# A block triangular inverse on four TensorE quadrants with other work between its levels, and expert slot weights carried as columns of a matmul

### Which function is being tuned?

```python
a_mat = jnp.einsum('nbhik,nbhjk->nbhij', kb, kc) * decay * strict
sol = lax.linalg.triangular_solve(a_mat + jnp.eye(C), rhs, left_side=True,
                                  lower=True, unit_diagonal=True)      # DeltaNet, C = 64
S = S * w_t + (S @ -kk_t) * (kk_t * a_t) + v_t * k_t                    # RWKV-7, token by token
h = rmsnorm(x, lp['norm2']) * (1.0 + sc2) + sh2
x = x + g2 * (routed(h) + shared(h))    # routed: top 8 of 64 experts, each row of weight ew:
y = swiglu(x[tok_b], w_gu[e], w_down[e]); out = zeros.at[row_tok].add(y * row_w[:, None])
```

### What does the change do?

Three things change. In `solve`, the old inverse is no longer subtracted into an identity on DVE: products with the identity matrix add it in PSUM, DVE only masks X (with a bf16 mask that holds the sign), and ACT copies both the new inverse and its transpose, which TensorE now makes by four 128 x 128 transposes for each group and level (`turn_pairs`). The matmuls of a level cover all four 64 x 64 quadrants. Second, work that stood before each solve is placed between its levels (`fill` on TensorE, `prepare` on DVE, and the like on ACT): query-key products, state products, the low-rank gates and key norms for DeltaNet, and the `PK` pairs, state products and right-hand sides for RWKV. GpSimd's masks are gone. Third, in the expert loop `weigh` and the DVE product for it are gone: each expert's token weights, split into three bf16 parts, are extra columns of the identity that the one-hot matrix is turned with; that matmul (134 columns in place of 128) moves behind `combine`, and ACT sums the three parts.

```diff
+def fillers(l, kind, k):
+    if kind == "gdn":
+        return [[(("qk", g), "V") for g in range(2)],
+                [(("kS", 1), "A"), (("qS", 1), "A")],
+                [(("half", l + 1, 0, 1), "V")] * bool(ahead_parts(l)) +
+                [((s, g), "A") for g in range(2) for s in ("wdT", "gdT")],
+                [((s, g), "V") for g in range(2) for s in ("wpre", "apre")],
+                [(("rgate", g), "A") for g in range(2)] + [(("modT", l + 1, 0), "V")] * bool(ahead_parts(l))][k]
+    return [[(("PK", 0, d, e), "V") for d in range(2) for e in range(2)],
+            [(("PK", 1, d, e), "V") for d in range(2) for e in range(2)],
+            [(("cc", 1), "A"), (("S0T", 1), "V")] + [(("RS", e), "A") for e in range(2)],
+            [(("R", 0), "A")],
+            [(("R", 1, e), "A") for e in range(2)]][k]
+
...
+                QUADRANTS = [(0, 0), (1, 1), (0, 1), (1, 0)]
...
+                    def to_heads(g, k):
+                        out = [tile(l, ("X", kind, g, k, b)) for b in range(2)]
+                        if k == 0:
+                            pe.wait_ge(at_ready, l * 4 + (2 * ki + g + 1))
+                        else:
+                            need(l, ("Y", kind, g, k - 1, 1))
+                        for q in range(4):
+                            for b, e in QUADRANTS:
+                                d, h = q // 2, 2 * (q % 2) + e
+                                ins = pe.matmul(out[b][half(e), 64 * q:64 * q + 64], AT[g][half(b), d, h, half(b)],
+                                                Tm[g][half(b), d, h, :] if k else eye[half(b), :], start=True, stop=True,
+                                                skip_group_check=True)
+                                if q == 3 and b != e:
+                                    ins.then_inc(filled, 1)
+
+                    def turn_pairs(g, k):
+                        b = tile(l, ("TT", kind, g, k))
+                        need(l, ("Y", kind, g, k, 1))
+                        pe.nop().then_inc(narrow_turns, 1)
+                        for q in range(4):
+                            d, h = q // 2, 2 * (q % 2)
+                            last = pe.transpose(b[:, 128 * q:128 * q + 128],
+                                                Tm[g][:, d, h:h + 2, :].rearrange("p h n -> p (h n)"), ident)
+                        last.then_inc(filled, 1)
+                        pe.nop().then_inc(narrow_turns, 1)
+
+                    def to_blocks(g, k):
+                        out = [tile(l, ("Y", kind, g, k, e)) for e in range(2)]
+                        if k:
+                            need(l, ("TT", kind, g, k - 1))
+                        for q in range(4):
+                            for e, b in QUADRANTS:
+                                pe.matmul(out[e][half(b), 64 * q:64 * q + 64],
+                                          Tt[g][half(e), q, b, :] if k else eye[half(e), :], eye[half(e), :],
+                                          start=q == 0, stop=False, skip_group_check=True)
+                        need(l, ("X", kind, g, k, 1))
+                        for q in range(4):
+                            for e, b in QUADRANTS:
+                                ins = pe.matmul(out[e][half(b), 64 * q:64 * q + 64],
+                                                Tt[g][half(e), q, b, :] if k else eye[half(e), :], Z[g][half(e), b, q, :],
+                                                start=False, stop=True, skip_group_check=True)
+                                if q == 3 and e != b:
+                                    ins.then_inc(filled, 1)
+
+                    def last_level(g):
+                        out = [tile(l, ("YT", kind, g, e)) for e in range(2)]
+                        need(l, ("TT", kind, g, LEVELS - 2))
+                        for q in range(4):
+                            for e, b in QUADRANTS:
+                                pe.matmul(out[e][half(b), 64 * q:64 * q + 64], eye[half(e), :], Tt[g][half(e), q, b, :],
+                                          start=q == 0, stop=False, skip_group_check=True)
+                        need(l, ("X", kind, g, LEVELS - 1, 1))
+                        for q in range(4):
+                            for e, b in QUADRANTS:
+                                ins = pe.matmul(out[e][half(b), 64 * q:64 * q + 64], Z[g][half(e), b, q, :],
+                                                Tt[g][half(e), q, b, :], start=False, stop=True, skip_group_check=True)
+                                if q == 3 and e != b:
+                                    ins.then_inc(filled, 1)
+
+                    for k in range(LEVELS):
+                        for g in range(2):
+                            to_heads(g, k)
+                            if k:
+                                turn_pairs(g, k - 1)
+                        if k < LEVELS - 1:
+                            for g in range(2):
+                                to_blocks(g, k)
+                            fill(k)
+                    for g in range(2):
+                        last_level(g)
...
-                    for k in range(1, LEVELS):
-                        for g in range(2):
-                            out = [tile(l, ("X", kind, g, k, b)) for b in range(2)]
-                            pe.wait_ge(lm_ready, 2 * LEVELS * (2 * l + ki) + (2 * k + g + 1))
-                            need(l, ("T1", kind, g, 1) if k == 1 else ("Y", kind, g, k - 1, 1))
-                            blocks(out, Lm[k % 2][g], Tm[g])
-                        for g in range(2):
-                            if k < LEVELS - 1:
-                                out = [tile(l, ("Y", kind, g, k, b)) for b in range(2)]
-                                need(l, ("X", kind, g, k, 1))
-                                if k > 1:
-                                    need(l, ("YT", kind, g, k - 1, 0))
-                                    need(l, ("YT", kind, g, k - 1, 1))
-                                blocks(out, TT[g], XX[g])
-                            out = [tile(l, ("YT", kind, g, k, b)) for b in range(2)]
-                            if k == LEVELS - 1:
-                                need(l, ("X", kind, g, k, 1))
-                                need(l, ("YT", kind, g, k - 1, 0))
-                                need(l, ("YT", kind, g, k - 1, 1))
-                            blocks(out, XX[g], TT[g])
...
+                def gdn_fill(k):
+                    if k == 0:
+                        for g in range(2):
+                            key_products("qk", g, 0)
+                    elif k == 1:
+                        pe.wait_ge(state_in, l * 32 + 32)
...
-                solve(0)
+                    key_products("kk", g, 1)
+                solve(0, gdn_fill)
...
+                def rwkv_fill(k):
+                    if k < 2:
+                        for d in range(2):
+                            key_pairs("PK", KTh, k, d)
...
-                    pe.wait_ge(w_ready, n + 1)
...
                     for f in range(2):
-                        pe.transpose(P[:, tb, 128 * f:128 * f + 128], act_[i][:, 128 * f:128 * f + 128], ident)
+                        last = pe.transpose(P[:, tb, 128 * f:128 * f + 128], act_[i][:, 128 * f:128 * f + 128], ident)
+                    last.then_inc(t_full, 1)
+
+                def turn_onehot(i, n, free=None):
+
+                    pe.wait_ge(oh_ready, n + 1)
+                    if free is not None:
+                        pe.wait_ge(t_ready, free)
+                    pe.nop().then_inc(narrow_turns, 1)
                     for g in range(2):
-                        last = mm(P[:, tb, 256 + 128 * g:384 + 128 * g], oh[i][:, g, :], identb, True, True)
-                    last.then_inc(t_full, 1)
-
-                def weigh(i, n):
-
-                    for g in range(2):
-                        last = pe.matmul(P[:, gb, 0:1], ow[i][:, g, :], cst("ones")[:, 0:1], start=g == 0, stop=g == 1,
-                                         skip_group_check=True)
+                        last = mm(turned_oh[:, g, :], oh[i][:, g, :], identw[:, i, g, 0:TURNED], True, True)
                     last.then_inc(w_full, 1)
...
                     turn(u, n, None if first and u == 0 else n)
-                    if not (final and u == 1):
-                        weigh(1 - u, n + 1)
                     if not (first and u == 0):
                         combine(1 - u, n - 1)
+                    if not (final and u == 1):
+                        turn_onehot(1 - u, n + 1, n + 1)
                     down_proj(u, n, s0, [l * DOWN_LAYER[s] + 16 * (it + 1) + 16 * (s == 3) for s in (s0, s0 + 1)],
...
+                def updated(kind, k):
+                    for g in range(2):
+                        dst = Tm[g].rearrange("p d (q e) n -> p e (d q) n", e=2)
+                        for e in range(2):
+                            name = ("Y", kind, g, k, e)
```

(108 more changed lines are left out.)

450 lines of the change are left out of this document (225 added, 225 removed).

### Where does the old version spend its time?

The page is one execution under the profiler, slowest core; times in us unless marked ns, Lnnn a source line. Parts: engine busy times, 40 slices in busy tenths (PEclk is TensorE's granted clock), DMA queues, the critical chain, the costliest instruction groups (busy, mean ns, idle before and its releaser), DMA issues.

```text
span 1915.7 us, 35317 instructions
## 1 busy us (share of the span) xinstructions
PE 1744.4 (91%) x14178; PEld 1014.0 (53%) x14178; DVE 638.7 (33%) x1291; ACT 479.1 (25%) x1031; POOL 289.8 (15%) x368
## 2 busy tenths in 40 slices
PE   5999778889999999999869997797899999999995
PEld 2456668545555555555434566684555555555552
DVE  1154775342222222222122556853422222222222
ACT  1134544231111111111122345342311111111111
POOL 0000505038500000000000014140584000000000
PEclk8999889889999999999989998898899999999998
DMA  9986200357999999999567730004499999999991
GB/s 383 332 254 264 90 4 4 118 198 305 404 395 391 404 394 394 393 390 397 231 250 277 250 144 3 4 3 155 194 360 406 386 401 391 394 402 392 400 388 47
DMA packets 98733, 526.29 MB, mean 275 GB/s; under 512 B 12752, under 2 KB 23592, under 8 KB 41672
## 3 DMA queue, kind: packets, MB, share of 16 engines
q1 hardware_dynamic: 81024, 505.51, 66.9%
q10 hardware_dynamic: 17608, 19.36, 3.4%
HBM read 515.14 MB, written 1.90 MB: 270 GB/s over the span
## 4 chain that ended last, share of the span: by engine, by line
PE 82%; DVE 9%; ACT 2%; issue 2%; DMA 2%; DVEq 1%; PEldq 0%; ACTq 0%; SPq 0%; PEld 0%
PE P L1313 23%; PE P L757 17%; PE P L1349 12%; PE P L1295 9%; PE P L1361 6%; PE P L968 6%; DVE W L1885 2%; DVE PR L1885 2%; PE P L1333 1%; DVE ring L1885 1%; DMA ring<-in_ada_w 1%; PE P L797 1%; PE P L1278 1%; DMA ring<-in_w_in 1%; DVE small L1885 1%
## 5 line engine op out<-in xcount | busy, mean ns | idle before, releaser
L1313 PE MATMUL P<-ring,PR 128*64 128x512 f32 x2080 | 457.6, 592 | 2.1 <-DVE PR L2426 1.4
L1313 PEld LDWEIGHTS P<-ring,PR 128*64 128x64 f32 x2080 | 151.4, 137 | 295.3 <-issue 295.3
L757 PE MATMUL P<-ring,hT 128*128 128x512 f32 (+2 forms) x640 | 254.0, 557 | 7.3 <-ACT hT L1485 2.6
L1349 PE MATMUL P<-W,z 128*64 128x512 f32 x1040 | 237.5, 598 | 2.3 <-ACT z L1804 2.3
L1885 DVE TENSOR_TENSOR y_parts<-P,y_parts 128x512 fp32r<-128x512 f32 x130 | 83.8, 686 | 342.0 <-ACT y_parts L1813 342.0
L757 PEld LDWEIGHTS P<-ring,hT 128*128 128x128 f32 x640 | 117.6, 193 | 139.5 <-issue 126.2
L1295 PE MATMUL P<-z,PR 128*128 128x128 bf16 x2080 | 178.2, 219 | 1.0 <-DVE z L1885 1.0
L1295 PEld LDWEIGHTS P<-z,PR 128*128 128x128 bf16 x2080 | 135.6, 98 | 53.1 <-issue 53.1
L2430 DVE SCALAR_TENSOR_TENSOR PR<-P,small,PR 128x256 f32<-128x256 f32 x65 | 43.3, 666 | 356.4 <-ACT PR L1799 356.4
L1813 ACT ACTIVATE y_parts<-P 128x512 fp32r<-128x512 f32 x130 | 70.5, 595 | 324.8 <-PE P L1349 324.8
L1361 PE MATMUL P<-y_parts,onehot_turned 128*128 128x512 f32 x520 | 139.8, 412 | 6.3 <-DVE y_parts L1885 6.3
(11 more groups left out here) (383 smaller groups left out, 1986.9 us busy)
## 6 DMA issues: line engine op xcount, KB each, us to landing
ring<-in_moe_w_gu SPq DMA_DIRECT2D x130, 2048.0 KB, 10.6
W<-in_moe_w_down SPq DMA_DIRECT2D x130, 1024.0 KB, 9.4
ring<-in_ada_w SPq DMA_DIRECT2D x24, 2048.0 KB, 11.7
ring<-in_w_in SPq DMA_DIRECT2D x20, 1024.0 KB, 14.0
ring<-in_w_out SPq DMA_DIRECT2D x4, 2048.0 KB, 9.9
W<-z ACTq DMA_DIRECT2D x16, 336.0 KB, 8.2
ring<-in_shared_w_gu SPq DMA_DIRECT2D x2, 2048.0 KB, 8.4
ring<-in_w_in SPq DMA_DIRECT2D x4, 672.0 KB, 7.0
```

What stands on the lines that cost most here:

```text
L757: return pe.matmul(out, lhsT, rhs, start=start, stop=stop)
L1313: last = pe.matmul(P[64 * s:64 * s + 64, gb, :], xe[i][:, k, 64 * s:64 * s + 64], v3(ring[s0 + s][:, :], KD)[:, k, :], start=k == 0, stop= ...
L1349: last = pe.matmul(P[64 * s:64 * s + 64, xy[h], :], aeT[i][:, f, 64 * s:64 * s + 64], down[s0 + s][:, f, 512 * h:512 * h + 512], start=f = ...
```

### How fast was the old version?

| | |
|---|---|
| time, median of 3 runs | 1925.45 us (1923.73 to 1930.0) |
| profiled execution | 1917.48 us, span 1915.7 us |
| PE, DVE, ACT, POOL busy | 91%, 33%, 25%, 15% of the span |
| share of the chain that ended last | PE 82%, DVE 9% |
| idle of L1313 (gate and up projection) | 2.1 us in all, beside 457.6 us busy |
| DMA rate, 820 to 940 us (expert stage) | mean 386 GB/s, at most 437 GB/s in one of 40 slices |
| weight transfers in that stretch, issue to landing | 12.2 us gate/up, 9.6 us down (medians) |

### What happened to the run time?

The kernel now needs 2.4% less time.

The changed kernel takes 1882.41 us (median, 1870.08 to 1883.44) beside 1925.69 us for the kernel before on the same chip: a ratio of 0.9755, 95% interval 0.9717 to 0.9793, or 43 us less. Two later measurements of the same kernel gave 0.9731 (0.9698 to 0.9765) and 0.9739 (0.9714 to 0.9764), so the gain is 2.5 to 2.7%. The time lies inside the forecast range, and the change is 0.6 of the forecast 72 us.

A forecast was written before the change was run, and what follows sets the result against it. TensorE was taken to pace the expert loop, and serial work ahead of the solves to be the mixing stage's gain; 27 us plus 45 us made 72 us off, giving 1853 us, range 1810 to 1900.

The forecast's parts named there:

- The mixing stages: Both layers' mixing stages: less serial work ahead of the two solves, 20 to 25 us per layer, 45 in all.
- The slot weights: Expert loop: two slot-weight matmuls leave TensorE's order, 0.42 us for each of 65 pairs, 27 us, if weights keep up.
- The work ahead of the solves: Mixing stage: serial work gone, 10 us of DVE for DeltaNet; for RWKV about 11 us, with some 3 for the bonus.
- The solve: Inside each solve: no cheaper; a level falls from 5.6 to 6 us to near 4.5, some 12 us of fillers offset it.
- The other side, 1932 us: Quadrants overlap no further, each of four solves grows about 15 us, DMA queue caps the expert loop; slower 0.07.

The follow-up runs named there:

- the expert part alone: Only the slot weights as columns, without separate weight matmuls, applied to the kernel before, solve and surroundings left as before: 1900.49 us, ratio 0.9852.

### Why the forecast held, and which term was off

The kernel became 43 us faster (ratio 0.9755), forecast 72. The main cause is the expert loop: the two f32 slot-weight matmuls of each pair are gone from the order of an engine that hardly waits, and a pair 0.46 us shorter makes 29 of the 47 us by which the two profiled executions differ. The mixing stages gave 20, less than half of the 45 forecast. The time still fell inside the range of 1810 to 1900 us because that reached 47 us above the forecast of 1853.

**The slot weights, forecast 27 us: right.** I read 0.42 us of TensorE time per pair between the turned one-hot matmul and the combine, and said that all of it leaves the pair. The pair went from 15.91 to 15.45 us, in the full change and with the expert part alone (ratio 0.9852). That the weight transfers could keep up was right too: 6.3 MB in 15.45 us are 407 GB/s, and with half of the combine left out a pair ran at 422 GB/s with TensorE still busy 99% of the time.

**The work ahead of the solves, forecast 10 us for DeltaNet and 14 for RWKV per layer: it fell by more, but little of it had been waiting.** From the first DVE product for the DeltaNet matrix to the solve's first matmul it was 26.2 us and became 2.4; from the first RWKV transpose to that solve it was 27.1 and became 10.9 to 12.6. That is 39 to 40 us per layer. But TensorE had worked there too. The windows of the kernel before over these two stretches of the first layer (us, busy time and records of PE, PEld, DVE, ACT and POOL, granted clock, DMA share, GB/s):

```profile
187.00:213.00 26.00, 17.79 (x122) 12.51 (x120) 24.23 (x53) 13.40 (x27) 9.46 (x8) 0.82 0.45 162
269.40:296.60 27.20, 24.98 (x174) 22.02 (x174) 21.27 (x51) 6.35 (x13) 7.54 (x7) 0.75 0.00 1
```

Ahead of DeltaNet TensorE stood idle for 8 us, and the forecast 10 us of DVE work are about that. Ahead of RWKV it was busy for 25.0 of 27.2 us, so the 14 us that were counted there as serial work were largely TensorE's own, which moved into the solve with the products. Taken together with its solve, the DeltaNet part fell by 5 and 11 us in the two layers and the RWKV part by only 3 and 7.

**The solve, forecast unchanged at 40 us: this is the step that failed.** The prediction said that a level falls from 5.6 or 6 us to 4.5, and that some 12 us of fillers (the work placed between the levels) take back what the levels win. By its own numbers that does not balance: 5.5 levels win 6 to 8 us, so each solve should have grown by 4 to 6. A level did fall to 4.45 us where nothing disturbed it, yet the DeltaNet solves went from 40 to 59 and 53 us and the RWKV solves from 40 to 51 and 49, 53 us in all. The fillers alone are 52 of these: 12 to 16 us of TensorE time per solve, and TensorE is the limit there, since between the first level and the last it waits for other engines for under 1 us. So the levels together won nothing: three things took back what they gained.

First, rows of small matmuls do not hold 4.45 us a level: with nothing between the levels the RWKV solve takes 40.0 us, as long as the old one at much the same granted clock (0.96, before 0.97 and 0.93). TensorE stops there for 0.4 to 1.2 us every 3.4 to 4.5 us, 6.4 us in all. Second, with the fillers between the levels these gaps shrink to 1 to 3 us per solve, but the granted clock over the four solves is 0.88 to 0.93, where it was 0.93 to 0.97. That is 43 us at 1.2 GHz after 16, and by estimate costs up to 14 us; what lowered the clock is not shown, and TensorE was busy for 89 to 90% of these stretches in both traces. Third, the last level has a tail of its own: the sigmoids and the decay and key products were put between the last DeltaNet level and the first product with the finished inverse, where ScalarE's copies of the inverse and DVE's copy of that product wait for them. From the last level to the solve's end it took 11.5 to 12.5 us; with that work moved ahead to the fourth and fifth level, 7.5 to 8.1 us, and the kernel fell from 1875.3 to 1867.3 us in the same rounds (ratios 0.9739 and 0.9674). With all moved work put back ahead of the solves the two mixing stages were 9 us slower than before the change, so their gain is the interleaving's and not the denser algorithm's.

**Behind the DeltaNet solve, forecast no change: 3 to 5 us lost.** From the solve's last matmul to the first RWKV transpose it took 16.3 us and now takes 19.5 to 21.2. The windows of the kernel before and of the changed one over that stretch of the first layer (us, busy time and records of PE, PEld, DVE, ACT and POOL, granted clock, DMA share, GB/s):

```profile
253.00:269.00 16.00, 7.93 (x71) 7.03 (x67) 13.26 (x31) 9.04 (x15) 0.00 (x0) 0.88 0.04 10
```

```profile
236.00:248.00 12.00, 7.90 (x228) 7.47 (x220) 7.53 (x14) 7.75 (x15) 0.00 (x0) 0.73 0.01 1
248.00:267.00 19.00, 10.97 (x64) 9.51 (x60) 13.21 (x30) 5.50 (x11) 0.00 (x0) 0.68 0.04 9
```

The granted clock was 0.88 there and is 0.68: more of the stretch runs at 1.2 instead of 2.4 GHz, behind a tail (the first of the last two lines) in which TensorE was busy 7.9 of 12 us. The output products took 7.6 us and take 10.8. In one layer of one trace of the version with the shorter tail they took 7.6 us again and the stretch 16.2; in its three other such stretches it stayed at 19.4 to 21.0, so a fuller tail does not always keep the clock. The Trainium skill (TensorE: Matmul & The Clock Gate, Part 1: The HAM clock gate) says that idling throttles the clock and activity releases it; the 0.68 behind the idle tail agrees, and the three stretches that stayed slow behind the fuller tail show that this is not all.

**The other side, 1932 us: not near.** It asked that the four quadrants overlap no further than two and that the DMA queue hold the pairs back, which it did not. Sixteen matmuls took 0.47 to 0.63 us over four quadrants, and 0.94 over two. The Trainium skill (TensorEngine Tiling (Array Packing), Key Properties) says that different tiles load weights and multiply in parallel, and the trace agrees. With the two pairs of quadrants kept apart by the order of the matmuls the kernel lost 21 us, in step with the 1.2 us by which a level grew. But each of the four solves did grow, by 9 to 19 us, for the reasons above.

So the sum forecast 27 + 45 came out as 29 + 20, and the 20 is the difference of two much larger numbers: 39 to 40 us per layer less ahead of the solves, and 22 to 31 more inside them.

### What carries over to other kernels?

Moving work from a stretch where one engine is the limit into one where another is wins only the difference: look how long the engine that does the moved work really stood idle at the old place, count what it costs on the engine that sets the pace at the new one, and look at what stands last in that engine's, and each copying engine's, order before the result is handed on. Price a denser algorithm by its loop with nothing in between, since gaps without a named cause, the clock and the handovers can eat what the array wins. In a loop whose limiting engine hardly waits, a small instruction taken out of its order is worth its own time every turn, and that is the surest term of such a sum.

### What did the runs show of the hardware?

- Sixteen f32 matmuls of 64 x 64 by 64 over four quadrants take 0.47 us at full clock, 29 ns each, and over two quadrants 0.94 us. Reordering them so that each group uses two quadrants at a time cost only 0.1 to 0.3 us where groups follow each other, since the next group's quadrants ran beside them.
- Rows of such matmuls have gaps for which the profile names no cause. In the DeltaNet solve with nothing between its levels the idle gaps of 0.4 to 1.2 us stand about 125 matmul records apart (126, 126, 125, 125 and 126 from 225 to 244 us), each record with its weight load. With the records of TensorE's waits and signals counted too, it is 255 to 257 instructions from gap to gap, also in the RWKV solve of that layer. The Trainium skill (Runtime: NRT & Kernel Launch, Instruction fetch mechanics) says that instructions are fetched in blocks of 256 and that crossing a block is mostly hidden. The spacing agrees with the block; the cost here was not hidden. No run shows the fetch itself. It fits that fillers with longer matmuls reduced the gaps: from 185 to 350 us they came to 11 us with fillers ahead and to 4 with fillers between.
- Making the identity products twice added 3,072 matmul and weight-load instructions, worth 24 us of array time, and cost 49 us. Gaps of this kind grew by some 12 to 14 us in its trace, and 19 to 23 us more of the four solves ran at 1.2 GHz, by estimate up to 11 us. Together that is about the whole, though no run takes the two apart.
- The granted clock can be lower at the same busy share: over the four solves it was 0.93 to 0.97 before the change and 0.88 to 0.93 after, with TensorE busy for 89 to 90% of the time in both traces.
